# Down weights scaled at other units, a step of the next front reordered, halo copies on Pool

### What is the reference?

```python
def mixer(h, ...):
    proj = h @ w_in + b_in
    xin, bg, cg, q, k, v, o, ig, fg, gate_c, gate_m = split(proj)
    y_conv = bg * causal_dwconv(cg * xin, conv_mix_w)      # 3 taps, needs 2 columns of the past
    ...                                                    # mLSTM, merge, w_out

def conv_ffn(h, w_up, conv_ffn_w, w_down):
    a, gt = jnp.split(h @ w_up, 2, axis=-1)                # D_FF = 2816 = 22 x 128 channels each
    a = causal_dwconv(a, conv_ffn_w)                       # 3 taps
    return (jax.nn.silu(a) * gt) @ w_down

x = x + gt1 * mixer(rmsnorm(x) * (1 + sc1) + sh1)
x = x + gt2 * conv_ffn(rmsnorm(x) * (1 + sc2) + sh2)       # gt2: one gate a channel, from c
return rmsnorm(x, g_final)
```

### What was edited?

The first two down-weight tiles of pass 0 are scaled behind up units 17 and 19 instead of ahead of `up_g` in units 20 and 21; the third keeps its place between the last two `up_g`. In the list of jobs, `transp` of a finished group comes ahead of `one` instead of behind it. The copies that bring two halo columns into `a_s` and out to `ahalo` run on Pool; the halo columns are written out in the first half alone, and in the first half they are brought in only while the buffer is fresh (both `a_s` buffers, the one `u_t`), since they are zero there and stay so.

```diff
             def unit_c(j):
-                S.op("dve", lambda e: e.tensor_copy(out=u_t[:, T0:T0 + 2], in_=uhalo[:, j, :]), reads=[r_uh], writes=[r_u])
+                if not first or j == 0:
+                    S.op("dve", lambda e: e.tensor_copy(out=u_t[:, T0:T0 + 2], in_=uhalo[:, j, :]), reads=[r_uh], writes=[r_u])
...
-                    S.op("dve", lambda e: e.tensor_copy(out=uhalo[:, j, :], in_=u_t[:, NT:NT + 2]), reads=[r_u], writes=[r_uh])
+                    if first:
+                        S.op("dve", lambda e: e.tensor_copy(out=uhalo[:, j, :], in_=u_t[:, NT:NT + 2]), reads=[r_u], writes=[r_uh])
...
             def up_a_lin(j, si, parts):
                 a_s, r_a = as_t[j % 2], r_as[j % 2]
-                if parts[0][0] == T0:
-                    S.op("dve", lambda e: e.tensor_copy(out=a_s[:, T0:T0 + 2], in_=ahalo[:, j, :]), reads=[r_ah], writes=[r_a])
+                if parts[0][0] == T0 and not (first and j >= 2):
+                    S.op("pool", lambda e: e.tensor_copy(out=a_s[:, T0:T0 + 2], in_=ahalo[:, j, :]), reads=[r_ah], writes=[r_a])
...
-                S.op("dve", lambda e: e.tensor_copy(out=ahalo[:, j, :], in_=a_s[:, NT:NT + 2]), reads=[r_a], writes=[r_ah])
+                if first:
+                    S.op("pool", lambda e: e.tensor_copy(out=ahalo[:, j, :], in_=a_s[:, NT:NT + 2]), reads=[r_a], writes=[r_ah])
...
                 if j % 4 == 3 or j == NFF - 1:
                     free_w(si_a)
-                if j >= NFF - 2:
-                    dn_tile(0)
                 up_g(j - 1, gsl[(j - 1) // 4][1], tbs)
                 if (j - 1) % 4 == 3:
                     free_w(gsl[(j - 1) // 4][1])
-            dn_tile(0)
+                if j in (17, 19, 21):
+                    dn_tile(0)
             up_g(NFF - 1, gsl[(NFF - 1) // 4][1], tbs)
...
-                    seq.append([end, one] + late)
+                    seq.append([end] + late + [one])
                     late = []
                 late = [lambda g=g, tiles=tiles: transp(tiles, hT, chunks[groups[g][0]][0], r_h1[g], G1, r_G1, SH1)]
```

### Where does the old version spend its time?

How to read it: one execution, slowest core, us unless ns; L and a number is a source line. 1 busy time by engine, 2 the same in 40 slices (tenths; PEclk the granted TensorE clock), 3 DMA queues, 4 the chain that set the end, 5 groups by cost and what they waited for, 6 DMA issues and landing times.

```text
span 1378.8 us, 21313 instructions; the slowest of 8 cores (1367.7 to 1378.8 us)
## 1 busy us (share of the span) xinstructions
PE 1252.0 (91%) x7525; PEld 688.8 (50%) x7662; DVE 710.2 (52%) x1371; ACT 531.7 (39%) x1013; POOL 67.4 (5%) x103
## 2 busy tenths in 40 slices
PE   0677999987889999999978999988999999999997
PEld 0345455665656655666634444444444444444443
DVE  0474332576833356566664423378733366655534
ACT  2464122654512225444423231465521145554202
POOL 1000000000000000000000000000000000000000
PEclk9997999999999999999999999999999999999999
DMA  9967024266593466333353682505346074423503
GB/s 177 232 180 129 18 39 75 53 117 110 94 206 55 84 124 122 62 62 59 58 111 82 166 154 51 103 1 92 88 96 114 14 148 92 83 40 64 106 0 123
DMA packets 35128, 130.38 MB, mean 95 GB/s; under 512 B 2764, under 2 KB 3020, under 8 KB 35024
## 3 DMA queue, kind: packets, MB, share of 16 engines
q0 software_dynamic: 24944, 93.74, 39.7%
q1 hardware_dynamic: 10080, 35.27, 7.7%
HBM read 214.34 MB, written 8.39 MB: 162 GB/s over the span
## 4 chain that ended last, share of the span: by engine, by line
PE 73%; DVE 10%; ACT 6%; issue 6%; DMA 4%; DVEq 0%; POOL 0%; ACTq 0%; SPq 0%; POOLq 0%
PE psum L508 46%; PE psum L1256 10%; PE psum L793 4%; PE psum L1111 4%; PE psum L1346 2%; DMA wslot<-w_ada 2%; DVE arena L1184 2%; PE psum L691 2%; DMA arena<-xin 2%; DVE arena L1192 1%; ACT arena L1181 1%; PE psum L484 1%; DVE C L869 1%; DVE wslot L1205 1%; ACT sqj L433 1%
## 5 line engine op out<-in xcount | busy, mean ns | idle before, releaser
L508 PE MATMUL psum<-arena,wslot 128*128 128x512 bf16 (+1 forms) x4542 | 818.6, 338 | 20.6 <-DVE arena L1192 4.0
L508 PEld LDWEIGHTS psum<-arena,wslot 128*128 128x128 bf16 x4640 | 451.2, 98 | 372.8 <-issue 30.2
L1256 PE MATMUL psum<-wslot,arena 128*128 128x512 bf16 x688 | 155.3, 384 | 7.5 <-DVE wslot L1205 4.9
L1184 DVE SCALAR_TENSOR_TENSOR arena<-arena,pcol_t 128x1028 f32<-128x1028 f32 (+1 forms) x88 | 113.2, 1286 | 52.3 <-ACT arena L1181 47.0
L1256 PEld LDWEIGHTS psum<-wslot,arena 128*128 128x128 bf16 x704 | 69.0, 99 | 92.3 <-issue 13.2
L1067 ACT ACTIVATE arena<-psum,pcol_t 128x512 bf16<-128x512 f32 (+1 forms) x80 | 47.9, 602 | 162.0 <-PE psum L508 160.9
L433 ACT ACTIVATE sqj<-arena 128x1024 bf16<-128x1024 f32 (+1 forms) x49 | 51.6, 1054 | 141.3 <-DVE arena L1259 99.5
L1186 ACT ACTIVATE arena<-arena 128x1028 f32<-128x1028 f32 (+1 forms) x44 | 46.6, 1059 | 121.4 <-DVE arena L1184 121.4
L1071 DVE TENSOR_TENSOR arena<-psum,arena 128x512 f32<-128x512 f32 (+1 forms) x40 | 23.4, 585 | 72.2 <-PE psum L508 71.2
L1111 PE MATMUL psum<-wslot,arena 128*128 128x512 bf16 (+1 forms) x265 | 59.7, 379 | 0.5 <-DVE arena L492 0.2
L793 PE MATMUL psum<-wslot,arena 128*128 128x512 bf16 (+1 forms) x266 | 58.7, 379 | 0.4 <-issue 0.2
(11 more groups left out here) (176 smaller groups left out, 1088.4 us busy)
## 6 DMA issues: line engine op xcount, KB each, us to landing
wslot<-w_in POOLq DMA_DIRECT2D x32, 1024.0 KB, 10.6
arena<-xin SPq DMA_DIRECT2D x32, 512.0 KB, 15.2
wslot<-w_ada POOLq DMA_DIRECT2D x12, 1024.0 KB, 12.9
wslot<-w_up_a POOLq DMA_DIRECT2D x10, 1024.0 KB, 9.4
wslot<-w_up_g POOLq DMA_DIRECT2D x10, 1024.0 KB, 12.2
wslot<-w_down POOLq DMA_DIRECT2D x8, 1024.0 KB, 8.4
y<-arena SPq DMA_DIRECT2D x16, 512.0 KB, 2.7
xt<-xin SPq DMA_DIRECT2D x15, 512.0 KB, 5.0
```

The costliest lines, as they stand in the source:

```text
L508: S.op("pe", lambda e: e.matmul(psum[:, b, 0:n], lhsT=wv[:, k, wcol0:wcol0 + 128], rhs=src[:, k, t0:t0 + n], start=(k == 0), stop=(k == 7) ...
L1184: S.op("dve", lambda e: e.scalar_tensor_tensor(out=t3[:, T0:NT], in0=a_s[:, s_ + T0:s_ + NT], scalar=pcol[:, cw + s_:cw + s_ + 1], in1=t3[ ...
L1256: S.op("pe", lambda e: e.matmul(psum[:, b, :], lhsT=act_t[jj][:, t0:t0 + 128], rhs=wv[:, jj % 8, :], start=(jj == 0), stop=(jj == NFF - 1) ...
```

### What were the times without the change?

| | us |
|---|---|
| median of the timed runs | 1385.5 |
| lowest of them | 1382.64 |
| the profiled execution's own time | 1380.06 |
| its span (core 2, the slowest of 8: 1367.7 to 1378.8) | 1378.8 |
| TensorE matmuls busy | 1252.0 (91%) |
| VectorE busy | 710.2 (52%) |
| ScalarE busy | 531.7 (39%) |
| Pool busy | 67.4 (5%) |

### What was predicted before the run?

The prediction took TensorE to bound the kernel where the change acts. From 1385.5 us it took 4.9 for the scalings and 1.5 for the copies, giving 1379, set to 1378.0 as the lowest run lies below its median; range 1370.0 to 1386.0.

### Did it help?

Change in run time: -0.72%.

The kernel after takes 1373.24 us (median; 1372.74 to 1375.25) beside 1385.08 us before: a ratio of 0.9928 with a 95% interval of 0.9916 to 0.9939, or 8 to 12 us of some 1385. The profiled execution took 1372.99 us with a span of 1371.7 us on core 4, the slowest (1362.9 to 1371.7 us over the cores).

The account below looks back on a forecast made before the run.

Parts of the forecast that it names:

- 4.9 us on moving the scalings: Turn from up to down projection, both halves: TensorE's down matmuls wait 4.9 us for three scalings; nearly all comes back.
- 1.5 us on the copies: Halo copies taken off VectorE: perhaps 0.5 us returns in the up projection and perhaps 1 us in the mixer.
- TensorE is the limit in the up projection: Up projection: TensorE busy 79.63 of 80 us late in the second half, so 14.6 us of copies return perhaps 0.5 us.
- a 2.28 us scaling should hide: Up projection: scalings of 2.28 us on VectorE, spread over earlier units, should hide, returning nearly all of 4.9 us.
- the order of two steps in the jobs of the down projection: Down projection: swapped transposes still follow the same norm end and down block; the 4.0 us hole stays, gain 0 us.
- the way to the other side: Pool delivers halo columns late, ScalarE's evictions queue in some 44 units at 0.3 us each; near 1395 us, slower chance 0.01.

### Why was the prediction right and wrong?

The predicted 1378 us within 1370 to 1386, faster by less than 2%, held: 1373.24 us, ratio 0.9928 (0.9916 to 0.9939). The way to it did not, and that the sum came near is luck: it put 4.9 us on moving the scalings, which alone brought 2.5, and 1.5 us on the copies, which alone brought some 7.

**The main cause.** The largest part of the gain came from one two-column copy that left VectorE: the halo columns brought into the feed-forward's buffer. With that copy alone changed, the stages behind the first half's mixer (from its last output matmul to the last down matmul) took 824.9 us instead of 831.6; the whole change brought them to 823.0, and with that copy alone put back on VectorE in the kernel after, they took 827.5. So it is worth 6.7 of the 8.6 us on the one side and 4.5 on the other. Before, the copy stood on VectorE behind the multiplications of the unit before, and ScalarE could not empty the next unit's PSUM banks until it was done. How often is seen in what ended ScalarE's idle time ahead of those evictions (us, times), before and after; L1167 is the copy, L508 the projections' matmuls:

```profile
  DVE arena L1167: 14.5, 38
  PE psum L508: 4.6, 12
```

```profile
  PE psum L508: 14.0, 29
```

In 38 cases, 21 of them in the first half, the evictions waited for the copy; after, they wait for TensorE and no longer for any copy. In the first half VectorE and ScalarE had run in turn, 6.95 us a unit beside TensorE's own 6.93, so what was added to VectorE could not be worked off. Added were the three scalings of down weights, 2.28, 2.28 and 1.75 us long (the prediction took 2.28 for each), and at the first turn TensorE stopped for 2.11, 2.30 and 1.04 us. With the scalings left out and every copy still in its old place, those stages took 822.5 us. The loop without room and the added work cost together; taking away the work brings back 9.1 us, taking away all halo copies 7.9. The granted clock of TensorE has little part in it. An estimate of what it cost is (1 - granted clock) x length over the first half's up and down projections: 3.3 us before and 2.8 after, as means over the cores.

**What failed first: TensorE is the limit in the up projection, so the copies return perhaps 0.5 us there.** The step read TensorE's busy share, 79.63 of 80 us, as proof that VectorE had time to spare. That row is from the second half, and there it holds: the up projection takes 154.8 to 154.9 us with and without the copies. Each unit there has two evictions, and the second still waited 0.33 us for TensorE (core 2, from 1243 to 1255 us). The loss was in the first half, with three evictions a unit. In a stretch of three of its units VectorE and ScalarE were busy 62% and 48% of the time:

```profile
663.49:684.35 20.86, 20.70 (x142) 13.73 (x143) 12.95 (x25) 10.10 (x15) 0.70 (x1) 1.00 0.35 64
```

Neither looks full, but 6.72 of the 6.95 us of a unit were steps of one or the other that waited for each other in turn. The loop's period was as long as TensorE's, and that no busy share tells. All halo copies together brought a ratio of 0.9947 (0.9927 to 0.9966), some 7 us where 1.5 us had been put down; the second half's mixer, part of that, got 0.6 us shorter.

**What failed next: spread over earlier units, a 2.28 us scaling should hide, so nearly all of 4.9 us come back from moving it.** Moved alone it brought a ratio of 0.9982 (0.9972 to 0.9992), some 2.5 us: the first half's down projection got 2.1 us shorter and its up projection 2.1 us longer. The scaling was moved to units that had as little room as the ones it came from, and TensorE stopped there for 1.88 us behind each. Once the copy is out of the loop the early place matters little: 823.7 us behind the mixer with the scaling in its old place, 823.0 in its new one; the two ratios, 0.9947 and 0.9928, have intervals that overlap, so whether it adds anything is not settled.

**The cost to win back was larger than 4.9 us.** The prediction took the down matmuls' own wait for the scaling. The scaling also held up TensorE one step earlier, as a wait of the up projection's matmuls for a bank (2.11 us before, in the brackets of the last row), which is put down to the multiplications that stood behind the scaling in VectorE's queue, not to the scaling. Together these waits are 7.0 us; leaving the scaling out brought 9.1 us, and where the other 2 us lie is not shown.

```profile
691.45 2.29 DVE L1205 TENSOR_TENSOR wslot<-wslot,gt2bc 128x4096 bf16<-128x4096 bf16 x1
...
693.65 1.35 DVE L1192 TENSOR_TENSOR arena<-psum,arena 128x512 bf16<-128x512 f32 x3
694.49 4.53 PE L508 MATMUL psum<-arena,wslot 128*128 128x258 bf16 x32 [2.11 <-DVE arena L1192]
```

**Right:** that the order of two steps in the jobs of the down projection, transposes ahead of the next tile's load, changes nothing (alone it had a ratio of 1.0004, 0.9993 to 1.0016): the transposes still stand behind the same end of a norm, and their wait of 4.0 us is there before and after. **Did not happen:** the way to the other side, Pool late with the halo columns in some 44 units. With the one copy moved to Pool, ScalarE's evictions waited once for it, 1.2 us; in the kernel after, never.

The Trainium skill, Perfetto Trace Analysis, section "Identifying the Most-Contended Engine", advises to find the engine with the highest occupancy and work on that first, and to judge TensorE by its FLOPs or its weight loads and not by its busy matmuls. In the three units above the weight loads were busy 13.73 of 20.86 us (66%), so TensorE comes first by that measure too, and yet the gain lay in a 0.16 us copy on an engine at 62%. The same page of the Trainium skill, section "Optimization Strategy", says to take the gaps on the busiest engine and follow what blocks it; by that way, the 2.11 us gap leads to the multiplications and from there to the scaling and the loop, and the trace agrees.

### What carries over to other kernels?

Where two engines hand work back and forth inside a unit, add up the loop (here 6.95 us), not the busy shares, and hold it against the pace of the engine that sets the rate: with no difference between them most of an extra operation on the loop reaches the end (here 5.45 us of 6.31 at the first turn), and moving it earlier within the same stage mostly moves the wait. Do it stage by stage: in the second half the same three scalings cost 1.54 us of waits. Then look for the smallest operation that closes the loop from one unit to the next; a tiny copy ahead of the next unit's evictions, queued behind the last unit's large work, can be worth many times its own duration (0.16 us in each of 44 units here, for 4.5 to 6.7 us in all). And count a delayed operation's price by taking it out, since the wait it causes may be booked to whatever stands behind it in the queue.

### What did the runs show of the hardware?

The granted clock of TensorE fell behind some of the holes at the turn. In the stretch from 690 to 710 us it was 0.91 to 0.93 on four of the eight cores before, and 0.91 on five with the order of the jobs alone changed, where TensorE still waits there; a mean with part of the stretch at the lower of the two levels, 1.2 GHz; down matmuls of 128x512 took up to 634 ns on core 0 there, beside a median of 379 ns. It was 1.00, the upper level of 2.4 GHz, on all eight cores in the kernel after and in each kernel in which no wait of over 2 us was left at this turn, but also on the other four cores before, which waited as long (2.3 us). From 712 to 726 us, behind the 4.0 us hole that stayed, it was 0.90 on core 4 after.

The same shows early in the first half's up projection of the kernel after. All eight cores stop there once for 1.9 to 2.0 us; on three of them the clock then falls (0.96 from 560 to 600 us on cores 3 and 4) and the up projection takes 160.2 us, on the other five it takes 158.4 to 158.5.

Pool's copies of 128x2 took 0.186 and 0.192 us in the median (out of the buffer and into it), little more than on VectorE (0.175 and 0.157 us, means), and one took 0.573 us. The Trainium skill, SBUF — State Buffer, section "Who interferes with whom", says that VectorE and Pool can lock each other out of a shared port for a whole instruction; no run here shows whether that made the long one, and nothing waited for it.
